# A hybrid decoder layer on eight cores: shorter warm-up, the residual added by products, and MLP units that also wait for a later unit to land

## The edit

The warm-up has 18 products instead of 25. Of the constants only the identity is loaded; GpSimd makes sel from it. The gate products of the third channel block stand ahead of the first key transposes. The residual h goes into the MLP's PSUM bank by a pair of products with the identity, before the MLP; the last squares and the multiplication by the final gain read that bank. The final gain is loaded into 16 rows and spread from there. Ahead of MLP unit n TensorE also waits until unit n + lead has landed, where lead is 10 for unit 14 and falls to 0 at unit 45.

```diff
+GAIN_ROWS = 16
+FIRST_LEAD = 10
...
-            sp.dma_start(consts[:, :], eye_sel).then_inc(eye_in, 16)
+            sp.dma_start(ident, eye).then_inc(eye_in, 16)
...
+            pool.wait_ge(eye_in, 16)
+            halves = ident.rearrange("p (h s) -> p h s", s=OWN)
+            pool.tensor_tensor(sel.rearrange("p (h s) -> p h s", s=OWN), halves[:, 0:1, :].to_broadcast([P, 2, OWN]),
+                               halves[:, 1:2, :].to_broadcast([P, 2, OWN]), ALU.add).then_inc(sel_ready, 1)
...
+            def add_residual():
+
+                for hf in range(2):
+                    pe.matmul(bank(DOWN)[half_of(hf), :], ident[:, half_of(hf)], h[:, :], start=True, stop=False)
+
...
+            def follow_landings(n):
+
+                lead = FIRST_LEAD * (UNITS - 1 - n) // (UNITS - 1 - UNIT_MLP)
+                if lead:
+                    wait_raw(pe, n + lead)
+                wait_raw(pe, n)
+
             def up(p, g):
...
                     if k == 0:
-                        wait_raw(pe, n)
+                        follow_landings(n)
...
-            keep_warm(2, 25)
+            keep_warm(2, 18)
...
+            gates(2)
             turn_keys(0)
-            gates(2)
             values_of(range(1))
...
             turn_h()
+            add_residual()
             pe.wait_ge(u2_ready, 2)
...
-            act.wait_ge(y_ready, 1)
-            act.activation(squares[:, :], y[:, :], ACT.Square, accum_out=sum_sq[:, FIN:FIN + 1]).then_inc(y_squared, 1)
+            act.wait_ge(mlp_used, UNITS - UNIT_MLP)
+            act.activation(squares[:, :], bank(DOWN), ACT.Square, accum_out=sum_sq[:, FIN:FIN + 1]).then_inc(y_squared, 1)
...
-            dve.tensor_tensor(y[:, :], bank(DOWN), h[:, :], ALU.add).then_inc(y_ready, 1)
-            dve.wait_ge(final_gain_in, 32)
-            dve.wait_ge(y_ready, 1)
-            dve.tensor_tensor(y_out[:, :], y[:, :], final_gain[:, :], ALU.mult).then_inc(y_gained, 1)
+            dve.wait_ge(final_gain_in, 16 * 2 * (OWN // GAIN_ROWS - 1))
+            dve.wait_ge(y_squared, 1)
+            dve.tensor_tensor(y_out[:, :], bank(DOWN), final_gain[:, :], ALU.mult).then_inc(y_gained, 1)
```

More of the change, by code:

```diff
@@ L69, in layer_kernel @@
 def layer_kernel(nc, x_cols, x_own, lru_blocks, w_stream, params_in, gate_w_in, final_g,
-                 eye_sel, bias_table, rope_table, out):
+                 eye, bias_table, rope_table, out):
     f32, f32r = mybir.dt.float32, mybir.dt.float32r
@@ L125, in layer_kernel @@
         gl_arg = sb("gl_arg", [P, CB * OWN])
-        conv_in, hidden, gate_r, gate_i, decay_a, f, z_rows, h, y, y_out, squares = place(
+        conv_in, hidden, gate_r, gate_i, decay_a, f, z_rows, h, y_out, squares = place(
             "recurrence", 2 * (5 * SEQ + CONV_WIDTH - 1),
@@ L130, in layer_kernel @@
              ("decay_a", [P, 2, SEQ])],
-            [("f", [P, PANEL_PAIRS, CB, 2, OWN]), ("z_rows", [P, 2, COLS]), ("h", [P, COLS]), ("y", [P, COLS]), ("y_out", [P, COLS]),
+            [("f", [P, PANEL_PAIRS, CB, 2, OWN]), ("z_rows", [P, 2, COLS]), ("h", [P, COLS]), ("y_out", [P, COLS]),
              ("squares", [P, COLS])])
@@ L162, in layer_kernel @@
         last_half_in = sem("last_half_in")
-        final_gain_in, xo_in = sem("final_gain_in"), sem("xo_in")
+        final_gain_in, gain_rows_in, xo_in = sem("final_gain_in"), sem("gain_rows_in"), sem("xo_in")
         eye_in, params_sem, rope_in, bias_in, gate_w_sem = (
@@ L167, in layer_kernel @@
         pool_step, dve_step = sem("pool_step"), sem("dve_step")
-        consts_ready, pad_zeroed = sem("consts_ready"), sem("pad_zeroed")
+        consts_ready, pad_zeroed, sel_ready = sem("consts_ready"), sem("pad_zeroed"), sem("sel_ready")
         hi_done, lo_done = sem("hi_done"), sem("lo_done")
@@ L194, in layer_kernel @@
         z_ready, up_turned, f_ready = sem("z_ready"), sem("up_turned"), sem("f_ready")
-        y_ready, y_squared, y_summed, y_mean, y_gained, rstd3_ready, final_done = (
-            sem("y_ready"), sem("y_squared"), sem("y_summed"), sem("y_mean"), sem("y_gained"), sem("rstd3_ready"), sem("final_done"))
+        y_squared, y_summed, y_mean, y_gained, rstd3_ready, final_done = (
+            sem("y_squared"), sem("y_summed"), sem("y_mean"), sem("y_gained"), sem("rstd3_ready"), sem("final_done"))
         ATT, LRU, N2, FIN, OWN_SCALE = 4, 5, 6, 7, 8
@@ L281, in _ @@
             for hf in range(2):
-                sp.dma_start(final_gain[hf * OWN:(hf + 1) * OWN, :], final_g[:, hf * COLS:(hf + 1) * COLS].to_broadcast([OWN, COLS]))\
-                  .then_inc(final_gain_in, 16)
+                sp.dma_start(final_gain[hf * OWN:hf * OWN + GAIN_ROWS, :], final_g[:, hf * COLS:(hf + 1) * COLS].to_broadcast([GAIN_ROWS, COLS]))\
+                  .then_inc(gain_rows_in, 16)
             for k in range(10, UNITS - UNIT_MLP):
@@ L413, in spread_scales @@
                 pe.wait_ge(rstd_ready, 1)
-                pe.wait_ge(eye_in, 16)
+                pe.wait_ge(sel_ready, 1)
                 pe.matmul(bank(OWN_SPREAD)[:, TILES:TILES + 1], sel[OWN:P, :], rstd[OWN:P, TILES - 1:TILES], start=True, stop=True)\
@@ L596, in down @@
                     last = two_halves(bank(DOWN), f[:, p, q % CB, q // CB, :], n, 2 * k * COLS,
-                                      p == 0 and q == 0, p == PANEL_PAIRS - 1 and q == 2 * CB - 1)
+                                      False, p == PANEL_PAIRS - 1 and q == 2 * CB - 1)
                     if k == 1:
@@ L805, in evacuate_up, with spread_final_gain @@
                 act.activation(z_rows[:, p % 2, :], bank(UP_BANKS[p % 2]), ACT.Relu, scale=rstd[:, N2:N2 + 1]).then_inc(z_ready, 1)
+            def spread_final_gain():
+                act.wait_ge(gain_rows_in, 32)
+                for hf in range(2):
+                    for at in range(hf * OWN + GAIN_ROWS, (hf + 1) * OWN, GAIN_ROWS):
+                        act.dma_start(final_gain[at:at + GAIN_ROWS, :], final_gain[hf * OWN:hf * OWN + GAIN_ROWS, :]).then_inc(final_gain_in, 16)
             def square_up(p):
@@ L814, in _ @@
                 square_up(p)
-            act.wait_ge(y_ready, 1)
-            act.activation(squares[:, :], y[:, :], ACT.Square, accum_out=sum_sq[:, FIN:FIN + 1]).then_inc(y_squared, 1)
+                if p == 0:
+                    spread_final_gain()
+            act.wait_ge(mlp_used, UNITS - UNIT_MLP)
+            act.activation(squares[:, :], bank(DOWN), ACT.Square, accum_out=sum_sq[:, FIN:FIN + 1]).then_inc(y_squared, 1)
             act.wait_ge(y_gained, 1)
@@ L1144 @@
     eye = np.eye(P, dtype=np.float32)
-    sel = np.tile(np.eye(OWN, dtype=np.float32), (2, 2))
     shared = {
@@ L1150 @@
         "gate_w": gate_w, "final_g": a(final_g).reshape(1, -1),
-        "eye_sel": np.concatenate([eye, sel], axis=1),
+        "eye": eye,
     }
```

## The program it belongs to

```python
u = rms_norm(x, norm1_g)
q, k, v, xl, gl = split(u @ w_in)                    # 1024 -> 5 x 512
attn = dilated_attention(rope(q), rope(k), v)        # 8 heads of 64
lru  = gelu(gl) * rg_lru(conv4(xl))                  # scan along the sequence
mixed = concat(rms_norm(attn, attn_out_g), rms_norm(lru, lru_out_g))
h = x + mixed @ w_out                                # 1024 -> 1024
f = square(relu(rms_norm(h, norm2_g) @ w_mlp_up))    # 1024 -> 4096
h = h + f @ w_mlp_down                               # 4096 -> 1024
out = rms_norm(h, final_g)                           # all in float32
```

## Where the time went without the edit

| | |
|---|---|
| time, median of 3 runs | 176.86 us (176.85 to 176.96) |
| the profiled execution | 176.39 us, its span 174.5 us |
| spans of cores 0 to 7 | 168.0, 170.7, 174.4, 174.5, 173.8, 173.8, 173.7, 173.7 us |
| mean granted TensorE clock of cores 0 to 7 | 0.994, 0.987, 0.919, 0.919, 0.917, 0.917, 0.918, 0.917 |
| core 3, busy | TensorE 94%, VectorE 39%, ScalarE 39%, GpSimd 14% |
| core 3, main DMA queue | 51.68 MB, 89.5% of the 16 engines' span |
| core 3, TensorE waits for the keys' rotation (line 488) | 1.2 us, once |
| core 0, TensorE waits for weights (line 366) | 4.0 us, 4 times |

### Profiler output for the unedited kernel

How to read it: one execution, slowest core, us unless ns; L and a number is a source line. 1 busy time by engine, 2 the same in 40 slices (tenths; PEclk the granted TensorE clock), 3 DMA queues, 4 the chain that set the end, 5 groups by cost and what they waited for, 6 DMA issues and landing times.

```text
span 174.5 us, 2008 instructions; the slowest of 8 cores (168.0 to 174.5 us)
## 1 busy us (share of the span) xinstructions
PE 163.9 (94%) x774; PEld 87.5 (50%) x774; DVE 68.1 (39%) x133; ACT 67.9 (39%) x107; POOL 24.7 (14%) x44
## 2 busy tenths in 40 slices
PE   7999999999999799988999899999999999999950
PEld 7988886866873258566652333333333233333310
DVE  2799907496379957899122300000000000000030
ACT  3799472429949979793510101110011001110011
POOL 1366102001002986000001010000000000000001
PEclk9999999999999999999999988888888888888886
DMA  4999999999999999999999999999999999994002
GB/s 70 309 310 321 354 270 367 329 342 355 325 317 321 349 336 359 342 300 282 319 303 358 302 359 344 332 357 338 342 366 329 332 359 336 353 292 162 0 0 60
DMA packets 9976, 51.93 MB, mean 298 GB/s; under 512 B 1264, under 2 KB 1648, under 8 KB 4464
## 3 DMA queue, kind: packets, MB, share of 16 engines
q1 hardware_dynamic: 9888, 51.68, 89.5%
q10 hardware_dynamic: 80, 0.13, 0.2%
HBM read 51.54 MB, written 0.26 MB: 297 GB/s over the span
## 4 chain that ended last, share of the span: by engine, by line
issue 41%; PE 34%; DVE 11%; ACT 9%; POOL 3%; POOLq 0%; ACTq 0%; DVEq 0%
PE ps L366 6%; PE ps L606 5%; PE ps L432 4%; PE ps L435 4%; PE ps L438 4%; DVE hidden L942 3%; ACT gate_i L723 2%; PE ps L384 2%; PE ps L378 2%; PE ps L381 2%; DVE gate_i L940 2%; ACT decay_a L729 1%; ACT gate_r L731 1%; DVE split L841 1%; PE ps L481 1%
## 5 line engine op out<-in xcount | busy, mean ns | idle before, releaser
L366 PE MATMUL ps<-raw,u 128*64 128x512 f32 x64 | 34.1, 687 | 0.5 <-DVE u L1065 0.5
L366 PE MATMUL ps<-raw,f 128*64 128x512 f32 x64 | 34.4, 700 | 0.0
L367 PE MATMUL ps<-raw,f 128*64 128x512 f32 x64 | 34.4, 700 | 0.0
L367 PE MATMUL ps<-raw,u 128*64 128x512 f32 x64 | 34.1, 687 | 0.0
L1072 DVE TENSOR_TENSOR y<-ps,h 128x512 f32<-128x512 f32 x1 | 0.7, 692 | 66.2 <-PE ps L367 66.2
L366 PEld LDWEIGHTS ps<-raw,f 128*64 128x64 f32 x64 | 10.0, 157 | 22.6 <-issue 22.6
L366 PEld LDWEIGHTS ps<-raw,u 128*64 128x64 f32 x64 | 9.4, 153 | 20.3 <-issue 19.5
L306 POOL TENSOR_TENSOR rstd<-mean_sq,minus_half 128x1 f32<-128x1 f32 x4 | 2.2, 550 | 97.7 <-DVE mean_sq L976 97.7
L810 ACT ACTIVATE f<-ps 128x512 f32<-128x512 f32 x4 | 2.4, 597 | 33.5 <-PE ps L569 33.5
L378 PE MATMUL ps<-split,u_hi 128*128 128x512 f32 x48 | 14.5, 411 | 0.0
L381 PE MATMUL ps<-split,u_hi 128*128 128x512 f32 x48 | 13.6, 391 | 0.0
(11 more groups left out here) (139 smaller groups left out, 253.9 us busy)
## 6 DMA issues: line engine op xcount, KB each, us to landing
raw<-w_stream_dram SPq DMA_DIRECT2D x43, 1024.0 KB, 19.5
xt<-x_cols_dram SPq DMA_DIRECT2D x8, 256.0 KB, 6.8
raw<-lru_blocks_dram SPq DMA_DIRECT2D x8, 256.0 KB, 7.1
raw<-w_stream_dram SPq DMA_DIRECT2D x2, 512.0 KB, 30.1
gate_w<-gate_w_dram SPq DMA_DIRECT2D x1, 256.0 KB, 14.3
xo<-x_own_dram SPq DMA_DIRECT2D x1, 256.0 KB, 8.0
final_gain<-final_g_dram SPq DMA_DIRECT2D x2, 128.0 KB, 7.6
bias<-bias_table_dram SPq DMA_DIRECT2D x1, 196.0 KB, 14.5
```

Source lines behind the costliest of these rows:

```text
L366: pe.matmul(dst[0:OWN, :], act, weights[:, first_col:first_col + COLS], start=first, stop=last)
L367: return pe.matmul(dst[OWN:P, :], act, weights[:, first_col + COLS:first_col + 2 * COLS], start=first, stop=last)
```

## Measured

The edit saved 3.4% of the run time.

The changed kernel takes 171.13 us (median of four; 170.06 to 171.33 without the one named next) against 176.86 us before. The ratio is 0.9657 (95% interval 0.957 to 0.9744): faster, by about 3.4%. Two recorded executions are left out of the ratio: one of 185.29 us, in which two cores stood at a mean clock of 0.83, and one of 172.71 us, which is not among the four of the median either.

What follows compares the result with a forecast made beforehand. The prediction took TensorE at clock 0.81 to bound the slow cores' MLP; terms -2.0 (warm-up), -0.6 (gate products), -0.4 (end) and +0.1 (residual products) summed to -2.9 us, giving 174.0 us, range 168.8 to 175.5.

Steps and rivals of the forecast that it cites:

- What bounds the MLP: MLP: slow cores bound by TensorE, core 3 without gaps at clock 0.81; core 0 at 1.00 overtakes its weights.
- The clock falls as before: MLP: TensorE's clock falls from 100 to 110 us on core 3 as before; expected, with 174.0 us predicted.
- +0.1 us for filling a pause: Ahead of the MLP: the residual products fill a pause there, +0.1 us.
- a fall already in the output products: Output products at 86 us: less idle time drops the clock, 13 us become 16; 178 us with landing wait; slower 0.08.
- The landing waits do nothing: MLP: TensorE at 0.81 takes 2.2 us per unit and stays behind the gate, so the waits do not bind.
- pauses keep the clock up: MLP: the pauses keep the clock up, products end near 160 us, time 168 to 170 us; chance 0.25.
- The working: MLP weights: counting back at 3.05 us per unit, unit 24 lands near 94.4 us.
- Seven warm-up products fewer: Kernel start: first real product follows the split ending at 6.77 us instead of 8.79, -2.0 us, arriving at the MLP.
- the gate products moved ahead: Ahead of the key transposes: the gate products hide part of a 1.2 us wait, -0.6 us.
- the 2.5 us forecast for this point: MLP start: the terms ahead of it, -2.0 for warm-up, -0.6 for gate products, +0.1 for residual products.
- -0.4 us at the end: Kernel end: the 0.69 us addition goes, but the gain multiplication now stands behind the squares, -0.4 us.

## Looking back

### Why the prediction was right in time and wrong in cause

The main cause of the measured gain is TensorE's clock in the MLP. Before, six of eight cores ran it at 0.81; after, all ran it at 1.00. On a second chip the kernel before does both: its executions with the fall (two neighbouring cores at a mean clock of 0.91 to 0.92) take 175.9 to 177.2 us and those without 171.6 to 172.2 us. That is 4.75 us between the medians (176.42 and 171.67), beside the 5.7 us that the change brought on the first chip. And it is the residual products that take this fall away: on a third chip, added alone to the kernel before, they gave 171.56 us and no fall in 12 executions, beside 11 falls in 17 and 176.57 us for the kernel before. What the rest of the change is worth without the clock is small: where neither falls, the changed kernel without its landing waits stood at 0.9963 (0.9925 to 1.0001) of the kernel before, 0.6 us.

The sum of the forecast, 174.0 us, missed by 2.9 us, and 171.1 us lay inside the range by luck.

- **What bounds the MLP: right, with one wrong word.** The slow cores were bound by TensorE at 0.81 and cores 0 and 1 by the weights. But 0.81 was called a mix of 1.2 and 2.4 GHz. It is a level of its own: the starts of core 3's last products before lie 0.53 us apart every time, where core 0's after lie 0.43 us apart. First the slowed core, then the other:

```profile
165.59 0.70 PE L366 MATMUL ps<-raw,f 128*64 128x512 f32 x1
...
166.12 0.70 PE L366 MATMUL ps<-raw,f 128*64 128x512 f32 x1
...
166.64 0.70 PE L366 MATMUL ps<-raw,f 128*64 128x512 f32 x1
```

```profile
159.83 0.59 PE L373 MATMUL ps<-raw,f 128*64 128x512 f32 x1
...
160.26 0.59 PE L373 MATMUL ps<-raw,f 128*64 128x512 f32 x1
...
160.69 0.59 PE L373 MATMUL ps<-raw,f 128*64 128x512 f32 x1
```

  The Trainium skill ("TensorE: Matmul & The Clock Gate", Part 1) names a peak-current limiter that sets the clock to 13/16 of 2.4 GHz, which is 0.8125; the trace agrees with that figure (0.81). The page has it take the whole die; the runs here differ, since single pairs fell, such as cores 2 and 3 at 0.919 beside cores 0 and 1 at 0.99 of the same die, and the measurement decides.

- **"The clock falls as before": the step that failed, and the likeliest case with it** (0.81 and 174.0 us forecast, 1.00 and 171.1 us measured). The residual products were entered as +0.1 us for filling a pause, and as a risk to the clock. They cost 0.33 us (from the start of the transposes of h to the MLP 1.67 us on core 0 after, 1.34 before). But they kept the clock up, which no term of the sum had. The forecast's other rival, a fall already in the output products with 178 us, did not come in the profiled execution: on core 3 the clock was 1.00 from 80 us to the end of the products.

- **"The landing waits do nothing": right, but for another reason.** The forecast held them idle because slowed cores would stay behind them. In truth the cores ran at full clock and did wait, and it made no difference: core 3 was busy 9.20 us of the stretch from 110 to 120 us, and all 10.00 us of it with the landing waits taken out. That kernel took 171.03 us, and its clock was 1.00 through 20 us without a gap. With the waits alone added to the kernel before, four of ten executions still fell. The other branch of the forecast, that pauses keep the clock up, with 168 to 170 us, was thus also wrong as a cause. But it is what took the range down to 168.8 us and made it wide enough to hold the time. (The working is also off by half a microsecond: 21 units of 3.05 us back from 158.9 us is 94.85 us and not 94.4.)

- **Seven warm-up products fewer (-2.0 us) and the gate products moved ahead (-0.6), to arrive at the MLP: failed.** The first real product came at 7.90, 7.12, 7.52 and 7.82 us on cores 0, 3, 4 and 7, against 8.69, 8.79, 8.03 and 7.96: 0.8 us earlier in the mean of all eight cores, and not 2.0. Fifty warm-up records took 8.05 us on core 3 before, and the forecast took their mean of 0.16 us for each one cut. But they speed up as they go, from 5 to 7 records in each of the first microseconds to 11 or 12 in each from 6 us on, and those cut are the short ones at the end: 14 of them at 12 per us take 1.2 us, an estimate from these rows. The 36 that stay took 5.83 us on core 3 and 7.16 us on core 0, and on four cores TensorE then waited 0.3 to 0.7 us for the first split.

  The moved gate products did hide the 1.2 us wait for the keys' rotation (0 to 0.2 us are left), but another took its place. TensorE now stood 2.0 us on every core for GpSimd's rotation of the own queries, a wait that was not there before. So the transposes behind it started at 68.1 us in the mean, where they had started at 67.9. The rotation itself took 4.0 us on core 3 instead of 2.1. Its long pieces now lie beside VectorE's two additions of 128 x 1024, which before began only near its end; no run separates the two. Core 3 before, then after:

```profile
66.37 0.32 POOL L329 TENSOR_TENSOR qg_rows<-rope_tmp 64x64 f32<-64x64 f32 x1
...
66.65 0.76 POOL L330 TENSOR_TENSOR qg_rows<-rope_tmp 64x64 f32<-64x64 f32 x1
...
67.16 2.48 DVE L841 TENSOR_TENSOR split<-raw,split 128x1024 fp32r<-128x1024 f32 x2
```

```profile
64.57 2.60 DVE L870 TENSOR_TENSOR split<-raw,split 128x1024 fp32r<-128x1024 f32 x2
...
64.79 1.30 POOL L335 TENSOR_TENSOR rope_tmp<-qg_rows,rope 64x64 f32<-64x64 f32 x1
...
66.17 1.18 POOL L336 TENSOR_TENSOR qg_rows<-rope_tmp 64x64 f32<-64x64 f32 x1
```

  On five cores the clock dropped to 0.50 (1.2 GHz) for some 3 us behind this wait. Core 0 after, the transposes behind the wait and two windows:

```profile
68.46 1.12 PE L503 MATMUL ps<-consts,qg_rows 128*128 128x128 f32 x4 [1.98 <-POOL qg_rows L337]
...
69.00:70.00 1.00, 1.00 (x5) 0.90 (x4) 0.39 (x2) 0.00 (x0) 0.10 (x1) 0.50 0.87 320
...
72.00:73.00 1.00, 1.00 (x8) 0.51 (x10) 1.00 (x3) 0.98 (x2) 0.00 (x0) 1.00 1.08 385
```

  Core 0's first MLP product came at 98.05 us after and 97.43 us before; core 4, with the same wait and no drop, had 96.47 and 96.81. Of the 2.5 us forecast for this point, 0.1 arrived there in the mean of all eight cores (97.2 against 97.3 us). The Trainium skill (the same page and part) has the clock gate throttle to 1.2 GHz after idling; the trace agrees on five cores (0.50), and three cores with the same wait of 2.0 us kept 1.00. The shorter warm-up without the moved gate products has no such wait: on another chip the transposes ahead of the MLP started at 94.9 us with it, and at 96.5 us with all 25 warm-up products. Where a core is bound by TensorE to the end this is worth something: with the fall, the kernel with 18 warm-up products alone took 175.3 to 175.6 us and the kernel before on the same chip 176.2 to 177.2. Where the weights set the end it is hidden.

- **"-0.4 us at the end": right, a little low.** From the squares on, core 0 needs 5.9 us after (163.39 to 169.3) and needed 5.75 us before (162.25 to 168.0), when 0.73 us for the addition stood ahead of them: 6.5 us together, so about -0.6.

- **What stays open.** Why two light products of 0.9 us stop a fall that comes 4 to 5 us later. Three readings fit: the MLP's full load no longer begins out of an idle TensorE (0.52 us idle before, none with the residual products), or the load on the way there is lighter, since of the 128 x 64 weights from the identity only 64 are not zero, or it matters that the MLP begins 0.3 us later. The run that should separate the first two, with dense products in the same pause, met a chip whose cores had fallen near 60 us or fell not at all, and says nothing. That the residual products do it by themselves is shown on one chip only. On a second it is shown for them together with the front (the shorter warm-up and the moved gate products): no fall in 9 executions, beside 9 in 16 before. On another, with falls that ended by themselves after some 15 us, they did not prevent the falls and changed 174.77 to only 174.47 us, and the gain there (172.08 us for the whole) came from the front (172.03 us without residual products and waits). Why the front is worth 2.7 us there stays open too.

### What to carry to other kernels

Where the profile shows TensorE without gaps at 0.81, price the clock first: here it was 4.75 us, more than all other terms of the change together. Price a change near the start of a dense stretch in both clock states, and repeat it on more than one chip before you name its cause; a change that bundles four edits must be taken apart, because the one meant for the clock (the landing waits) did nothing and the one meant for the tail (the residual products) did it. When work is pulled forward, look for the next engine in line: what was gained at the start went into a wait for GpSimd, whose work had itself become longer, and a half clock behind the wait.

### What the runs showed of the hardware that was not expected

- The fall to 0.81 takes both cores of a pair together, in different pairs from execution to execution, and the same program has it in 11 of 17 executions on one chip, 9 of 16 on another, and by its times (176.81 to 176.96 us) in all four on the first.
- On the chip of the profile before, it came 4.6 us after the first MLP product on core 3, and 4.2 to 4.7 us after it on all six cores that fell; cores 0 and 1, with the same products and the same 0.52 us idle directly ahead of them, did not fall.
- On one chip the clock came back to 1.00 by itself under full load after about 15 us at 0.81 on cores 4 to 7 and after 3 to 5 us on others; on the first it stayed down for 66 us, to the end of the products.
- The clock dropped to 0.50 behind a wait of 2.0 us on five cores and not on three.
- GpSimd's pieces of 64 x 64 took 1.2 to 1.3 us beside VectorE's additions of 128 x 1024, and 0.3 us apart from them.
